# A hybrid decoder step on eight cores: `w_out` goes into 30 places as memory comes free, and the output norm weights are multiplied in where the turned rows are converted

**Profiler page.** One profiled execution on the slowest core, in us unless ns is written; L12 is line 12 of the kernel. 1 busy time (PEld: TensorE's weight loads), 2 busy tenths in 40 slices (PEclk: granted clock), 3 DMA queues, 4 the chain that ended last, 5 costly groups with the idle time before them and its releaser, 6 DMA issues.

```text
span 1210.0 us, 16230 instructions; the slowest of 8 cores (1187.4 to 1210.0 us)
## 1 busy us (share of the span) xinstructions
PE 1140.5 (94%) x6562; PEld 887.1 (73%) x6562; DVE 775.6 (64%) x969; ACT 601.8 (50%) x777; POOL 172.6 (14%) x185
## 2 busy tenths in 40 slices
PE   4999889999899999999999898999999999999995
PEld 4999578998678999999997464555656656555553
DVE  4766684444672787655451535778888888777774
ACT  6432532333453534534443324667776777666663
POOL 3100012331331332133310131010000000000000
PEclk9899999999899999999999898878888888888888
DMA  8332664443662442355663019999999999999990
GB/s 271 98 105 88 179 197 122 124 126 119 187 190 78 139 140 82 101 189 188 206 207 113 15 53 253 338 327 330 340 326 331 343 329 328 341 326 332 337 332 24
DMA packets 69261, 249.72 MB, mean 206 GB/s; under 512 B 8853, under 2 KB 8946, under 8 KB 68794
## 3 DMA queue, kind: packets, MB, share of 16 engines
q1 hardware_dynamic: 56882, 206.80, 52.6%
q0 software_dynamic: 12304, 41.88, 11.1%
HBM read 245.19 MB, written 3.38 MB: 205 GB/s over the span
## 4 chain that ended last, share of the span: by engine, by line
PE 86%; DVE 4%; DMA 4%; ACT 2%; issue 2%; POOL 1%; SPq 1%; DVEq 0%; ACTq 0%; POOLq 0%
PE bank L97 23%; PE bank L98 23%; PE bank L99 23%; PE bank L586 2%; DMA zone_a<-in_w_out 2%; PE bank L975 2%; PE bank L894 1%; PE bank L602 1%; PE bank L862 1%; PE bank L866 1%; DMA zone_a<-in_x_t 1%; PE bank L601 1%; DVE w_lo L1049 1%; PE bank L736 1%; DVE zone_a L1100 1%
## 5 line engine op out<-in xcount | busy, mean ns | idle before, releaser
L97 PE MATMUL bank<-x_hi,w_lo 128*128 128x266 f32 (+1 forms) x992 | 295.2, 298 | 16.4 <-DVE x_lo L1054 11.5
L98 PE MATMUL bank<-x_lo,w_hi 128*128 128x266 f32 (+1 forms) x992 | 289.8, 292 | 0.0
L99 PE MATMUL bank<-x_hi,w_hi 128*128 128x266 f32 (+1 forms) x992 | 289.7, 292 | 0.0
L1049 DVE TENSOR_TENSOR w_lo<-w_raw,w_hi 128x1024 fp32r<-128x1024 f32 x166 | 203.4, 1229 | 87.4 <-ACT w_hi L1568 85.2
L1568 ACT ACTIVATE w_hi<-w_raw 128x1024 fp32r<-128x1024 f32 x166 | 174.9, 1057 | 132.9 <-PE bank L99 116.9
L97 PEld LDWEIGHTS bank<-x_hi,w_lo 128*128 128x128 f32 (+1 forms) x992 | 192.5, 194 | 18.7 <-DVE w_lo L1049 16.4
L98 PEld LDWEIGHTS bank<-x_lo,w_hi 128*128 128x128 f32 (+1 forms) x992 | 193.0, 195 | 1.1
L99 PEld LDWEIGHTS bank<-x_hi,w_hi 128*128 128x128 f32 (+1 forms) x992 | 192.3, 194 | 0.3
L1049 DVE TENSOR_TENSOR w_lo<-zone_a,w_hi 128x1024 fp32r<-128x1024 f32 x60 | 73.5, 1224 | 25.9 <-ACT w_hi L1568 25.6
L97 PE MATMUL bank<-w_hi,x_t_lo 128*68 128x512 f32 x192 | 83.7, 436 | 1.1 <-issue 1.1
L98 PE MATMUL bank<-w_lo,x_t_hi 128*68 128x512 f32 x192 | 83.5, 435 | 0.0
(11 more groups left out here) (383 smaller groups left out, 2144.6 us busy)
## 6 DMA issues: line engine op xcount, KB each, us to landing
w_raw<-in_w_in SPq DMA_DIRECT2D x97, 512.0 KB, 4.3
w_raw<-in_w_down SPq DMA_DIRECT2D x38, 512.0 KB, 9.7
zone_a<-in_w_up SPq DMA_DIRECT2D x37, 512.0 KB, 12.3
w_raw<-in_w_up SPq DMA_DIRECT2D x36, 512.0 KB, 12.7
zone_a<-in_w_down SPq DMA_DIRECT2D x36, 512.0 KB, 9.4
d_scores<-in_w_up SPq DMA_DIRECT2D x18, 512.0 KB, 12.4
d_scores<-in_w_down SPq DMA_DIRECT2D x18, 512.0 KB, 9.5
og<-in_w_up SPq DMA_DIRECT2D x10, 512.0 KB, 12.3
```

The source lines that it names most:

```text
L97: nc.tensor.matmul(out, llo, rhi, start=first, stop=False)
L98: nc.tensor.matmul(out, lhi, rlo, start=False, stop=False)
L99: return nc.tensor.matmul(out, lhi, rhi, start=False, stop=last)
L1049: V.tensor_tensor(low_part, place(i)[0], high.bitcast(F32), ALU.subtract).then_inc(lo_made, 1)
```

**Old kernel.**

- median of 3 runs: 1199.9 us (1199.89 to 1205.84)
- profiled execution: 1211.8 us, span 1210.0 us on core 7
- spans of cores 0 to 3: 1193.0, 1190.4, 1187.4, 1197.3 us, granted clock 0.924 to 0.933
- spans of cores 4 to 7: 1204.3, 1206.7, 1204.1, 1210.0 us, granted clock 0.902 to 0.908
- busy on core 7: PE 94%, DVE 64%, ACT 50%, POOL 14%
- DMA: 249.72 MB, mean 206 GB/s

**Task.**

```python
# D_MODEL 2048, D_FF 8192; prompt 512 + 16 rows, 8 decode sequences of 4 rows with 4096 past tokens
def rms_norm(x, g):
    xf = x.astype(jnp.float32)
    y = xf * lax.rsqrt(jnp.mean(xf * xf, axis=-1, keepdims=True) + EPS)
    return (y * g.astype(jnp.float32)).astype(x.dtype)

def mlstm_output(h, og, g):
    hn = rms_norm(h, g)
    o = jax.nn.sigmoid(og.astype(jnp.float32)).reshape(B, T, N_HEADS_M, HEAD_DIM_M)
    return (hn * o).reshape(B, T, MLSTM_WIDTH).astype(og.dtype)

def finish_layer(x, a_heads, m_out, lam_init, attn_out_norm, w_out, norm_ffn, w_up, w_down):
    a = (rms_norm(a_heads, attn_out_norm) * (1.0 - lam_init)).reshape(B, T, ATT_WIDTH)
    x = x + jnp.concatenate([a.astype(x.dtype), m_out.astype(x.dtype)], axis=-1) @ w_out
    hf = rms_norm(x, norm_ffn) @ w_up
    return x + jnp.square(jax.nn.relu(hf)) @ w_down

# ahead of it: norm and projection w_in (keys, queries, values, mLSTM inputs, gates),
# differential attention (paged cache for the decode rows), mLSTM heads with their matrix memory
```

**Change tried.**

`w_out` goes into 30 places, each group with a wait of its own; 16 of them stay in turn. New are the second half of the decode probabilities' region (`p_region`), four places over the turned mLSTM keys, one over the score table with the mask, and four over the weighted keys; `own_heads` moves to `p_region`. Chunks in some places that are used once share a semaphore in twos or fours. The rows `a_gain`, `m_gain` and `ffn_gain` and their products on GpSimd are gone; the weights come as columns in the packed constants and are multiplied in by ScalarE (`scale=`) and VectorE when a turned bank is converted, in one, two or four instructions a bank. The residual rows (`xo`) are fetched after the 13th chunk of `w_out` has been converted.

```diff
-        own_heads = qbd[:, :, :].rearrange("p h c -> p (h c)")
+        own_heads = p_region[:, 0:CH]
         p_own = work[OWN_P:OWN_P + LAST, 2 * T:2 * T + R]
-        xo, ffn_gain, x2, zr = (view(zone_b, i * DM, DM, rows=NO) for i in range(4))
+        xo, x2, zr = (view(zone_b, i * DM, DM, rows=NO) for i in (0, 2, 3))
...
-        late_places = [d_sc_all[:, 0:CH], d_sc_all[:, CH:2 * CH], own_heads, work[:, 0:CH]]
-        late_places += [view(zone_a, 4 * KC * NO + i * CH, CH) for i in range(4)]
-        late_places += [view(zone_b, 4 * DM + i * CH, CH) for i in range(ONCE)] + [og_all[:, :]]
-        for n, x in enumerate(late_places):
-            early = n < KC // XP
-            slots.append((x, x_or_late_in[n], 1) if early else (x, late_in[n - KC // XP], 0))
-        D_SC_SLOT, QBD_SLOT, WORK_SLOT, ZONE_A_SLOT, ZONE_B_SLOT, OG_SLOT = 6, 8, 9, 10, 14, 14 + ONCE
+        kept_semaphores = [(x, 1) for x in x_or_late_in] + [(x, 0) for x in late_in[:-1]]
         in_order = [1, 2, 3, 0, PAGE_SLOT, PAGE_SLOT + 1]
-        out_order = [1, 2, 3, 0, PAGE_SLOT + 1] + list(range(D_SC_SLOT, OG_SLOT + 1))
-        then_order = [n for n in out_order if not ZONE_B_SLOT <= n < OG_SLOT]
+        then_order = [1, 2, 3, 0, PAGE_SLOT + 1]
+        out_order, together, first_of = list(then_order), {}, {}
+
+        def add_places(name, places, kept, share=1):
+            first_of[len(slots)] = name
+            for at in range(0, len(places), share):
+                arrived, before = kept_semaphores.pop(0)
+                for x in places[at:at + share]:
+                    out_order.append(len(slots))
+                    if kept:
+                        then_order.append(len(slots))
+                    else:
+                        together[len(slots)] = 16 * (before + len(places[at:at + share]))
+                    slots.append((x, arrived, before))
+
+        add_places("parts", [p_region[:, CH:2 * CH]], True)
+        add_places("scores", [d_sc_all[:, 0:CH], d_sc_all[:, CH:2 * CH]], True)
+        add_places("heads", [own_heads], True)
+        last_of_keys = len(out_order) + 4
+        add_places("keys", [view(zone_b, i * CH, CH) for i in range(4)], False, share=4)
+        add_places("mask", [table_slot[:, :]], True)
+        add_places("queries", [work[:, 0:CH]], True)
+        add_places("memory", [view(zone_a, 4 * KC * NO + i * CH, CH) for i in range(4)], True)
+        add_places("weighted", [view(zone_b, 2 * DM + i * CH, CH) for i in range(4)], False, share=2)
+        add_places("state", [view(zone_b, 4 * DM + i * CH, CH) for i in range(6)], False, share=2)
+        add_places("gate", [og_all[:, :]], True)
...
+        def gained(i, dst, b, gains):
+            n = gains.shape[1]
+            ks, x = slice(4 * i, 4 * i + 4), b[:, 0:4 * NO].rearrange("p (k r) -> p k r", r=NO)
+            parts = [y[:, ks, :] for y in dst]
+            if n == 1:
+                return [(parts, x, gains)]
+            if n == 2:
+                return [([y[:, e:4:2, :] for y in parts], x[:, e:4:2, :], gains[:, e:e + 1]) for e in range(2)]
+            return [([y[:, j, :] for y in parts], x[:, j, :], gains[:, 4 * i + j:4 * i + j + 1]) for j in range(4)]
+
...
-                elif number == OG_SLOT:
-                    sp.wait_ge(mixed, 2)
+                elif number in first_of:
+                    what = first_of[number]
+                    if what == "parts":
+                        sp.wait_ge(used, OUT_0)
+                    elif what == "scores":
+                        sp.wait_ge(feature, 2 * HM)
+                    elif what == "heads":
+                        sp.wait_ge(selected, 1)
+                    elif what == "keys":
+                        sp.wait_ge(s_ready, HM)
+                    elif what == "mask":
+                        sp.wait_ge(masked, 2 * HM)
+                    elif what == "queries":
+                        sp.wait_ge(numbed, HM)
+                    elif what == "memory":
+                        sp.wait_ge(c_ready, 2 * HM)
+                    elif what == "state":
+                        sp.wait_ge(c_made, 4 * HM)
+                    elif what == "gate":
+                        sp.wait_ge(mixed, 2)
                 slot, arrived, _ = place(i)
...
             pool.wait_ge(m_inverted, 1)
-            G.tensor_tensor(heads(arows, VD), heads(arows, VD), spread(ainv[:, :], VD), ALU.mult).then_inc(pool_step, 1)
-            pool.wait_ge(pool_step, 5)
-            G.tensor_tensor(heads(arows, VD), heads(arows, VD), repeat(a_gain[:, :], HA), ALU.mult).then_inc(mixed, 1)
+            G.tensor_tensor(heads(arows, VD), heads(arows, VD), spread(ainv[:, :], VD), ALU.mult).then_inc(mixed, 1)
...
-            pool.wait_ge(pool_step, 6)
-            for n in range(HM):
-                store_state(n)
-            G.tensor_tensor(heads(hrows, MD), heads(hrows, MD), repeat(m_gain[:, :], HM), ALU.mult).then_inc(pool_step, 1)
-            pool.wait_ge(pool_step, 7)
+            store_state(0)
+            store_state(1)
+            pool.wait_ge(pool_step, 5)
             pool.wait_ge(og_made, 1)
             G.tensor_tensor(hrows, hrows, og[:, :], ALU.mult).then_inc(mixed, 1)
-            for n in range(HM, 2 * HM):
+            for n in range(2, 2 * HM):
                 store_state(n)
 
+            pool.wait_ge(lo_made, OUT_0 + last_of_keys)
             pool.dma_start(xo, a["x_own"]).then_inc(rows_in, 16)
-            pool.dma_start(ffn_gain, a["ffn_gain"]).then_inc(rows_in, 16)
-            pool.wait_ge(rows_in, 32)
-
-            for i in range(4):
-                cs = slice(i * 512, (i + 1) * 512)
-                pool.wait_ge(added, i + 1)
-                G.tensor_tensor(zr[:, cs], x2[:, cs], ffn_gain[:, cs], ALU.mult).then_inc(x_gained, 1)
             for half in range(2):
                 pool.wait_ge(y_made, 2 * half + 2)
                 pool.dma_start(o["y"][:, half * CH:(half + 1) * CH], x2[:, half * CH:(half + 1) * CH]).then_inc(stored, 16)
...
                         pe.wait_ge(mix_lo, 4)
-                        pe.wait_ge(x_gained, i + 1)
-                        turn_rows(zr[:, i * 512:(i + 1) * 512], sets[1][i:i + 1], x_turned)
+                        pe.wait_ge(added, i + 1)
+                        turn_rows(x2[:, i * 512:(i + 1) * 512], sets[1][i:i + 1], x_turned)
...
-            def trailing_rows(i, dst, b, count, hi_done, made):
+            def trailing_rows(i, dst, b, gains, count, hi_done, made):
 
                 dve.wait_ge(hi_done, count)
-                cs = slice(4 * i, 4 * i + 4)
-                V.tensor_tensor(dst[1][:, cs, :], b[:, 0:4 * NO].rearrange("p (k r) -> p k r", r=NO),
-                                dst[0][:, cs, :].bitcast(F32), ALU.subtract).then_inc(made, 1)
+                for out, x, gain in gained(i, dst, b, gains):
+                    ins = V.scalar_tensor_tensor(out[1], x, gain, out[0].bitcast(F32), ALU.mult, ALU.subtract)
...
-            def leading_rows(i, dst, b, count, turned_now, made):
+            def leading_rows(i, dst, b, gains, count, turned_now, made):
 
                 act.wait_ge(turned_now, count)
-                A(dst[:, 4 * i:4 * i + 4, :], b[:, 0:4 * NO].rearrange("p (k r) -> p k r", r=NO), ACT.Copy).then_inc(made, 1)
+                for out, x, gain in gained(i, dst, b, gains):
+                    ins = A(out[0], x, ACT.Copy, scale=gain)
...
+    put("attention_gain", columns(attn_out_norm))
+    put("memory_gain", columns(mlstm_out_norm))
+    put("ffn_gain", columns(norm_ffn))
```

More of the change, by code:

```diff
@@ L60 @@
                   ("decode_select", NO), ("second_half", 1), ("lane", 1), ("eps", 1),
-                  ("pair_bias", 2 * PAGE), ("pair_shift", PAGES // 4), ("own_bias", LAST)):
+                  ("pair_bias", 2 * PAGE), ("pair_shift", PAGES // 4), ("own_bias", LAST), ("attention_gain", 1), ("memory_gain", 2), ("ffn_gain", KC)):
     PACKED[_name] = (PACK, PACK + _n)
@@ L77 @@
 LEAD, LATE_LEAD = SPLIT - 1, SPLIT
-PAGE_SLOT, PERMANENT, ONCE = 4, 10, 6
+PAGE_SLOT, LATE_SEMAPHORES = 4, 18
 KRING = 2
@@ L127, in build @@
         q_gain, k_gain = sb("q_gain", [NO, HD]), sb("k_gain", [P, 1])
-        a_gain, m_gain = sb("a_gain", [NO, VD]), sb("m_gain", [NO, MD])
         gate_bias = sb("gate_bias", [HM, 2])
         keep, m0 = sb("keep_rows", [HM, S]), sb("state_m", [HM, 1])
+        table_slot, = over(("score_table_and_rstd_rows", [P, CH], F32))
         table = sb("score_table", [P, T])
@@ L141, in build @@
         p_parts, = over(("p_parts", [P, 2, P_GROUP, 2 * R], F32R))
+        p_region, = over(("p_region", [P, 2 * CH], F32))
         d_tmp = sb("d_tmp", [P, 2, 2 * PAGE])
@@ L194, in build @@
         pair_bias, pair_shift = (pack[:, slice(*PACKED[n])] for n in ("pair_bias", "pair_shift"))
+        attention_gain, memory_gain, ffn_gain = (pack[:, slice(*PACKED[n])] for n in (
+            "attention_gain", "memory_gain", "ffn_gain"))
         own_bias = pack[0:R, slice(*PACKED["own_bias"])]
@@ L260, in build @@
```

(46 more changed lines are left out.)

**Estimate beforehand.** The last 450 us were taken as bound twice, by transfers (9.4 + 1.7, 11 us to gain) and by TensorE at its low clock (8 to 10 us). The smaller side counts, about 9 us: 1191 us, range 1185 to 1199.

**After the run.** The edit saved 1.3% of the run time.

The changed kernel took 1184.8 us in the median, against 1199.9 us before: ratio 0.9866, 95% interval 0.9837 to 0.9895, so 16.1 us less by the ratio (12.6 to 19.6). One thing is needed to read the two traces side by side: the profiled execution of the kernel before (1211.8 us) had a low granted clock on all its cores (0.90 to 0.93) and cores 0 to 3, which are used here, ended after 1187.4 to 1197.3 us, while in 24 other executions without a slower die the median granted clock over cores was 0.976 and the cores ended no earlier (1187.8 to 1205.8 us).

The account below looks back on a forecast made before the run.

Parts of the forecast that it names:

- six chunks of `w_out` more on chip: Ahead of the full stretch: places free about 20 us or more earlier take 6 x 1.57 = 9.4 us of transfers out.
- the DMA engines bound the last 450 us: From the middle of the MLP on: transfers at 334 GB/s, 1.57 us a chunk, bind, as does TensorE.
- this side: DMA side of the full stretch: 9.4 us for six chunks plus 1.7 us for the ffn row, 11 us.
- the row of ffn weights that is no longer loaded: Full stretch: 0.56 MB no longer loaded gives 1.7 us on the DMA side.
- TensorE bounds the same stretch: Last 450 us: TensorE at granted clock 0.82 to 0.88 binds too; its side gains 8 to 10 us.
- Two rates that agree: Last 450 us: a chunk takes 1.57 us by DMA; six matmuls of about 0.25 us need nearly the same.
- the sum of pauses, handover and small conversions at the residual: TensorE side, 730 to 800 us: 6.6 us wait goes, GpSimd's 1.27 us product and handover go, small conversions cost about 1 us.
- The cap: Last 450 us: the smaller side counts, TensorE's 8 to 10 us against DMA's 11 us, so about 9 us.
- the forecast's own sum: DMA side of the full stretch: 9.4 us from six chunks and 1.7 us from the ffn row, 11 us.
- carrying almost nothing until 728 us: Core 3 before the full stretch: DMA engines nearly empty until 728 us, then full to the end.
- The way in which the gain was to be lost: Last 400 us: TensorE granted 0.80 instead of 0.82 to 0.88, ending at 1200 us; within 0.5% had chance 0.25.

Follow-up runs that it names:

- the weights alone: Against the kernel before: its 20 places and their waits kept, only the norm weights moved to the conversions; 1198.7 us, ratio 0.996.

**Why the forecast of 1191 us was too high.**

**The main cause was forecast: six chunks of `w_out` more on chip (0.52 MB each) before the weights' transfers fill the DMA engines.** With all 30 places kept but the six new ones filled only at the last state product (TensorE's last matmul ahead of the stretch that streams weights), the kernel was 13.1 us slower than the changed one, which leaves 3.0 us of the 16.1 us gain; with the places alone and the norm weights left to GpSimd it gained 8.4 us. The forecast for the six chunks was 9.4 us; the 13.1 us are above it by less than the uncertainty of that comparison (4.7 us).

**That the DMA engines bound the last 450 us was right.** 4.46 MB more in that stretch, into memory that nothing reads, cost 16.0 us where their bytes say 13.3 us, and TensorE then stood idle for 14 of 100 us. In the traces the stretch from the last state product to the last matmul fell from 459.5 to 448.4 us (means over cores), 11.1 us. The forecast had 11 us for this side, 9.4 us for the chunks and 1.7 us for the row of ffn weights that is no longer loaded. So close an agreement is luck: two kernels that had 1.0 and 1.1 MB more weights than before 30 us into the stretch, but not the early chunks, had no shorter stretch (460.0 us each).

**That TensorE bounds the same stretch, and so caps the gain at 8 to 10 us, was wrong.** This is the step that failed. It took 0.25 us a matmul at a granted clock of 0.82 to 0.88 as TensorE's need. That was the clock of one execution; in 24 others of the same kernel the median was 0.976 and the cores ended no earlier. In the changed kernel's trace TensorE's clock is 1.00 from 800 to 1100 us, its matmuls follow each other every 0.23 us (1.4 us a chunk), and it pauses, while ScalarE waits for chunks to land. Two rates that agree (1.57 us a chunk) looked like two bounds; the one through the clock was a coincidence of that execution. Only a lower clock made TensorE's rate tell: on cores 4 to 7 of the same trace, granted 0.81 to 0.82 from 750 us on, the stretch took 469.3 us. So the sum of pauses, handover and small conversions at the residual (where the input rows are added back) bore on nothing that is seen: TensorE loses 4.6 us between 770 and 800 us after the change as it lost 4.3 us before, although GpSimd's product is gone, and the kernel is faster all the same. The Trainium skill, "Perfetto Trace Analysis", section "Identifying the Most-Contended Engine", says that the share of time in which matmuls are busy is not a good measure of how close a kernel is to roofline (the best the engine can do); the trace agrees: TensorE was busy 100 of 100 us at the low clock and 95 to 98 of 100 us at 1.00, and the DMA engines delivered 332 to 335 GB/s in both.

**The cap explains 2 of the 7 us by which the gain was too small.** Without it the forecast's own sum says 11 us, or 1189 us. The other 5 us were in no term. In the one trace of each, the last state product came 2.9 us earlier than on cores 0 to 3 of the kernel before (716.9 against 719.8 us); the last 2 us are inside the uncertainty.

**The stores of the memory state were left out of the sum, and what the change gained by them is not shown.** They are 2.1 MB on the same DMA engines, issued by GpSimd in program order behind its products; the forecast took these engines as carrying almost nothing until 728 us, while on core 3 of the kernel before 1.20 MB of stores went through them from 700 to 724 us. Their delay can cost much. Three more GpSimd products (7.2 us) ahead of 12 of the 16 stores, which nothing on TensorE's side waits for, made the changed kernel 10.6 us slower: the 12 stores then fell into the stretch in which the weights want the engines, and the weights of the first 30 us fell from 6.21 to 4.10 MB. The change itself issues 12 of 16 stores 3.3 us before the last state product, where before half of them started only 2.1 us before it. But in the 30 us after it the stores still brought 0.7 MB against 0.9 MB before (GpSimd's queue less the rows it loads, means over cores), so the saving seen there is small. Without any stores the changed kernel was 4.0 us faster, which is the size of the uncertainty.

**The parts.** The places alone gave 8.4 us, the weights alone 4.8 us, both 16.1 us; by the intervals the 2.9 us between 13.2 and 16.1 are not shown to be more than noise. The weights' half was thus worth 4.8 us without the places and 7.7 us with them (not clearly apart), where the forecast had 1.7 us for the row of ffn weights and nothing for the rest. The row was not run by itself, so how this half divides into row, stores and small operations stays open.

**Open.** The earlier last state product (2.9 us) is seen as well with the weights alone (716.8 us), whose stretch is no shorter (460.0 us) though the kernel gained 4.8 us. On core 0 it goes with TensorE's granted clock in the mLSTM heads: 0.51 from 674 to 684 us before, 0.83 after. In the traces of the other variants the same 10 us have 0.53 to 1.00 from core to core, so much of it may be that execution's and not the change's; this was not separated.

The way in which the gain was to be lost, TensorE granted 0.80 once its pauses were gone, did not come: the clock in that stretch was 1.00.

**What to carry to other kernels.**

Where a long stretch is bound by transfers, look for chunks that can be on chip before it begins: six of them (3.1 MB) were worth about 8 to 13 us here, near the 9.4 us of their transfers. Before a rate of TensorE is taken as a second bound, see whether its clock in that trace is the usual one, and whether the converting engine waits for TensorE or for the DMA. And look at what else goes through the DMA engines as the stretch begins: 7.2 us of idle products ahead of 12 small stores cost 10.6 us here, so such stores belong in the idle time ahead of it.

**What was not expected of the hardware.**

Stores of about 1 KB a partition beside streaming weights can take far more of the engines than their bytes. On core 1 of the changed kernel 1.59 MB on GpSimd's queue (1.03 MB of stores and 0.56 MB of residual rows) took 44.5% of 16 engines for 30 us, 8.4 us a MB (0.445 x 30 / 1.59), the weights beside them 3.75 us a MB (0.563 x 30 / 4.50), against 3.0 us a MB at the 334 GB/s of the later stretch. On core 3 of the same execution it was 4.4 us a MB (0.14 x 30 / 0.96). The residual rows are not the costly part: in the kernel without the stores they alone took 6.4 to 7.2% of the same 30 us, 3.4 to 3.9 us a MB (0.064 to 0.072 x 30 / 0.56). Why cores 0, 1 and 6 were hit, and others not, the traces do not tell; they are the three slowest cores of that execution (1182.8 to 1184.9 us, the others 1168.9 to 1177.1 us).

TensorE's granted clock after a short wait differed for the same code. In the mLSTM heads it resumed at 674 us on core 0 of both traces; the chain of the kernel before:

```profile
674.26 3.81 PE bank L912 x8
678.07 1.97 PE bank L914 x4
```

and of the changed kernel, the same instructions:

```profile
674.73 3.37 PE bank L939 x8
678.10 1.04 PE bank L941 x4
```

The last four matmuls took 1.97 us in one and 1.04 us in the other, about half the speed, as between the two levels of 1.2 and 2.4 GHz. Ahead of the first eight TensorE had the same wait of 4.2 us in both. Why the clock came back sooner in one, the traces do not tell.
